# Written-out last experts, a last second matrix fetched by column halves, and a final norm shared by two engines

### Which function is being tuned?

```python
def moe(h, w_router, b_router, w1, b1, w2, b2):
    logits = hf @ w_router + b_router
    top_vals, top_idx = lax.top_k(logits, 4)
    gates = softmax(top_vals)
    combine = sum(one_hot(top_idx, 32) * gates[..., None], axis=1)
    for e in range(32):
        gu = hf @ w1[e] + b1[e]                     # (256, 2048)
        g_ = minimum(gu[:, :D_FF], 7.0)
        u_ = clip(gu[:, D_FF:], -7.0, 7.0)
        act = g_ * sigmoid(1.702 * g_) * (u_ + 1.0)
        out = out + combine[:, e:e + 1] * (act @ w2[e] + b2[e])
...
x = x + moe(rmsnorm(x, ffn_norm), ...)
return rmsnorm(x, final_norm)    # x * rsqrt(mean(x * x) + eps) * gain
```

### Which lines change?

The last group is written out on every engine. The last expert has a path of its own:

- The last chunk of its first matrix is fetched as two transfers with a semaphore each, one for each row block.
- Its second matrix lies in a new input by column halves. The first half is one chunk, the second comes in two transfers. The products of a half put the even row blocks on the lower 64 partitions and the odd ones on the upper 64, the first half in UA, the second in YT.
- Expert 30 is scattered alone, by 12 products with 64 rows, behind the first matrix of expert 31. The last scatter is four float32 products: gT2 holds the gates of expert 31 twice, so that the product with yl also adds the two partition halves. gT2 is made during expert 30.
- The gather and the bias products for an expert behind the last are left out of the main path and stand in the branch.
- The squares go in the order of the scatter's column halves. VectorE multiplies three quarters by the gain as they come; behind the factor ScalarE scales two quarters and VectorE finishes two.

```diff
+        gT2 = at("gT2", o_masks + D, SEQ)
+        yl = [at(f"yl{c}", o_masks + D + SEQ + c * HALF, HALF) for c in range(2)]
+        junk = at("junk", o_xs, TB * D).rearrange("p (b d) -> p b d", b=TB)
...
-            with sp.Fori(1, NE // GROUP) as g:
+            with sp.Fori(1, GROUPS - 1) as g:
                 load_group(0, g)
+
+            for c in range(GROUP * CHUNKS):
+                e, j, i = NE - GROUP + c // CHUNKS, c % CHUNKS, slots[c % ERING][0]
+                sp.wait_ge(chunks_used, (NE - GROUP) * STEPS + 2 * (c - ERING + 1))
+                if e < NE - 1 or j < CHUNKS - 3:
+                    chunk(e, j, place[i], chunk_loaded[i])
+                elif j == CHUNKS - 2:
+                    sp.dma_start(place[i], w2_last[0, :, :]).then_inc(chunk_loaded[i], 16)
+                else:
+                    src, loaded = (w12[e, j, :, :], tail_loaded[0]) if j == CHUNKS - 3 else (w2_last[1, :, :], tail_loaded[1])
+                    sp.dma_start(place[i][:, 0:SLOT], src[:, 0:SLOT]).then_inc(chunk_loaded[i], 16)
+                    sp.dma_start(place[i][:, SLOT:CHUNK], src[:, SLOT:CHUNK]).then_inc(loaded, 16)
...
-            for q in range(4):
-                b, half = q // 2, slice(q % 2 * HALF, (q % 2 + 1) * HALF)
-                sp.wait_ge(h_ready, 2 * TB + q + 1)
+            for b, c, ready, n in ((0, 1, out_ready, 1), (1, 1, h_ready, 2 * TB + 1),
+                                   (1, 0, out_ready, 2), (0, 0, h_ready, 2 * TB + 2)):
+                half = slice(c * HALF, (c + 1) * HALF)
+                sp.wait_ge(ready, n)
                 sp.dma_start(out[b * P:(b + 1) * P, half], hs[:, b, half]).then_inc(out_saved, 16)
             sp.wait_ge(out_saved, 16 * 4)
 
...
+                    if final and i == GROUP - 2:
+                        a.wait_ge(gT2_done, 1)
+                        nc.scalar.activation(gT2[0:SLOTS, :], YT[0:SLOTS, SEQ:2 * SEQ], ACT.Copy).then_inc(gT2_ready, 1)
+                        nc.scalar.activation(gT2[SLOTS:P, :], YT[SLOTS:P, 0:SEQ], ACT.Copy).then_inc(gT2_ready, 1)
...
+                    if final and i == GROUP - 1:
+                        break
...
-            squares(2, range(4))
+            squares(2, (0, 2, 1, 3))
+            for b in range(TB):
+                root(2, b)
+            for b, c, n in ((0, 1, 3), (1, 0, 2)):
+                half = slice(c * HALF, (c + 1) * HALF)
+                a.wait_ge(rstd_ready, 2 * 2 + b + 1)
+                a.wait_ge(scaled_ready, n)
+                nc.scalar.activation(hs[:, b, half], hs[:, b, half], ACT.Copy, scale=rstd[:, b:b + 1])                    .then_inc(out_ready, 1)
...
+                    if final and i == GROUP - 1:
+
+                        for c, bk in enumerate((UA, YT)):
+                            v.wait_ge(chunks_used, u * STEPS + KD + 2 * (c + 1))
+                            nc.vector.tensor_copy(yl[c], bk[:, :]).then_inc(y_low, 1)
+                        break
...
+            def scaled(n, q):
+
+                b, half = q // 2, slice(q % 2 * HALF, (q % 2 + 1) * HALF)
+                v.wait_ge(squares_ready, 4 * 2 + n + 1)
+                nc.vector.tensor_tensor(hs[:, b, half], YSUM[q][:, :], gfin[:, half], ALU.mult).then_inc(scaled_ready, 1)
+
+            scaled(0, 0)
+            scaled(1, 2)
+            square_sum(2, 0, 3)
+            scaled(2, 1)
             square_sum(2, 1, 4)
-            result(0, 1)
-            inverse(2, 1)
-            result(1, 0)
-            result(1, 1)
+            for b in range(TB):
+                inverse(2, b)
+            nc.vector.scalar_tensor_tensor(out=hs[:, 1, HALF:D], in0=YSUM[3][:, :], scalar=rstd[:, 1:2],
+                                           in1=gfin[:, HALF:D], op0=ALU.mult, op1=ALU.mult).then_inc(h_ready, 1)
+            v.wait_ge(scaled_ready, 1)
+            nc.vector.tensor_scalar(hs[:, 0, 0:HALF], hs[:, 0, 0:HALF], rstd[:, 0:1], None, ALU.mult).then_inc(h_ready, 1)
...
+            def scatter_even(experts):
+
+                pe.wait_ge(y_low, 2 * experts)
+                for b in range(TB):
+                    t = slice(b * P, (b + 1) * P)
+                    for c in range(2):
+                        three(YSUM[2 * b + c][:, :], gTh[lo, t], gTl[lo, t], ysh[lo, c, :], ysl[c][lo, :], False, True)
+
+            def last_expert():
+
+
+                u, c0 = NE - 1, (GROUP - 1) * CHUNKS
+                for k in range(KD):
+                    if k % 2 == 0:
+                        pair_k = loaded_chunk(GROUPS - 1, c0 + k // 2, False)
+                    if k == KD - 1:
+                        pe.wait_ge(tail_loaded[0], 16)
+                    w = pair_k[:, (k % 2) * SLOT:(k % 2 + 1) * SLOT]
+                    for bk, c in ((GA, 0), (UA, F)):
+                        for part, c1 in ((lo, c), (hi, c + HALF)):
+                            ins = mm(bk[part, :], xgT[(GROUP - 1) // 2 % 2][:, k, hi], w[:, c1:c1 + HALF],
+                                     start=False, stop=k == KD - 1)
+                    ins.then_inc(chunks_used, 1)
+                scatter_even(u)
+                pe.wait_ge(act_ready, u + 1)
+                for c in range(4):
+                    ins = nc.tensor.transpose(GA[:, c * P:(c + 1) * P], act[:, c * P:(c + 1) * P], ident)
+                ins.then_inc(actT_done, 1)
+                pe.wait_ge(actT_ready, u + 1)
+                for c, bk in enumerate((UA, YT)):
+
+                    w = loaded_chunk(GROUPS - 1, c0 + KD // 2 + c, False).rearrange("p (k n) -> p k n", k=KD)
+                    for k in range(0, KD, 2):
+                        if c and k == KD // 2:
+                            pe.wait_ge(tail_loaded[1], 16)
+                        for part, kk in ((lo, k), (hi, k + 1)):
+                            a_k = actT[:, (kk % 4) * P + (kk // 4) * SLOTS:(kk % 4) * P + (kk // 4 + 1) * SLOTS]
+                            ins = mm(bk[part, :], a_k, w[:, kk, :], start=k == 0, stop=k == KD - 2)
+                        if k % 4:
+                            ins.then_inc(chunks_used, 1)
+                pe.wait_ge(gT2_ready, 2)
+                for c in range(2):
+                    pe.wait_ge(y_low, 2 * u + c + 1)
+                    for b in range(TB):
+                        mm(YSUM[2 * b + c][:, :], gT2[:, b * P:(b + 1) * P], yl[c], start=False, stop=True,
+                           skip_group_check=True).then_inc(scattered, 1)
...
+                    if final and i == GROUP - 2:
+                        for b in range(TB):
+                            ins = nc.tensor.transpose(YT[lo, SEQ + b * P:SEQ + (b + 1) * P], gpick[:, b, hi], ident)
+                        ins.then_inc(gT2_done, 1)
...
-            with pe.Fori(1, NE // GROUP) as g:
+            with pe.Fori(1, GROUPS - 1) as g:
                 for i in range(GROUP):
                     expert(0, g, i)
-            scatter(NE)
+            for i in range(GROUP - 1):
+                expert(0, GROUPS - 1, i)
+            last_expert()
...
+        "w2_last": w2[0][NE - 1].reshape(KD, P, 2, HALF).transpose(2, 1, 0, 3).reshape(2, P, CHUNK),
```

More of the change, by code:

```diff
@@ L68 @@
 GROUP = 4
+GROUPS = NE // GROUP
 PAIRS = NE // 2
@@ L79, in hybrid_block @@
 def hybrid_block(nc, x, mix_cols, w_in, pool_w, pool_scale, w_bp, w_ba, rel_bias, w_out,
-                 ffn_norm, ffn_cols, w_router, b_router, w12, b1, b2, final_norm, consts, bucket_hot, out):
+                 ffn_norm, ffn_cols, w_router, b_router, w12, w2_last, b1, b2, final_norm, consts, bucket_hot, out):
     f32, f32r, i32 = mybir.dt.float32, mybir.dt.float32r, mybir.dt.int32
@@ L261, in hybrid_block @@
         b1_high, b1_split = sem("b1_high"), sem("b1_split")
+        tail_loaded = [sem(f"tail_loaded{i}") for i in range(2)]
+        gT2_done, gT2_ready, out_ready = sem("gT2_done"), sem("gT2_ready"), sem("out_ready")
+        scaled_ready = sem("scaled_ready")
         iota_ready = sem("iota_ready")
@@ L373, in _ @@
                 with sp.Fori(1, ROUNDS) as r:
-                    with sp.Fori(0, NE // GROUP) as g:
+                    with sp.Fori(0, GROUPS) as g:
                         load_group(r, g)
-            for q in range(4):
-                b, half = q // 2, slice(q % 2 * HALF, (q % 2 + 1) * HALF)
-                sp.wait_ge(h_ready, 2 * TB + q + 1)
+            for b, c, ready, n in ((0, 1, out_ready, 1), (1, 1, h_ready, 2 * TB + 1),
+                                   (1, 0, out_ready, 2), (0, 0, h_ready, 2 * TB + 2)):
+                half = slice(c * HALF, (c + 1) * HALF)
+                sp.wait_ge(ready, n)
                 sp.dma_start(out[b * P:(b + 1) * P, half], hs[:, b, half]).then_inc(out_saved, 16)
@@ L450, in squares @@
                         a.wait_ge(scattered, 4 * PAIRS - 3 + n)
-                    nc.scalar.activation(hs[:, b, half], YSUM[q][:, :] if i == 2 else xs[:, b, half], ACT.Square,
-                                         accum_out=sq[:, q:q + 1]).then_inc(squares_ready, 1)
-                    if i != 1 and n % 2:
```

(125 more changed lines are left out.)

### What does the profiler show before the change?

How to read it: one execution, slowest core, us unless ns; L and a number is a source line. 1 busy time by engine, 2 the same in 40 slices (tenths; PEclk the granted TensorE clock), 3 DMA queues, 4 the chain that set the end, 5 groups by cost and what they waited for, 6 DMA issues and landing times.

```text
span 1118.7 us, 12754 instructions
## 1 busy us (share of the span) xinstructions
PE 1019.7 (91%) x5014; PEld 499.6 (45%) x5014; DVE 300.9 (27%) x682; ACT 220.2 (20%) x377; POOL 17.9 (2%) x26
## 2 busy tenths in 40 slices
PE   5999999999999999998989888888889888989896
PEld 5987776434343434343434343433333333324343
DVE  4866576221212121212121212111121212111212
ACT  5555644111111111111111111110111110111112
POOL 1200020000000000000000000000000000000000
PEclk9999999999999999999999999999999999999998
DMA  9954379999999999999999999999999999999993
GB/s 348 345 189 151 113 290 389 428 408 412 427 428 426 426 428 428 426 429 427 427 428 427 429 428 425 429 427 428 428 428 427 428 426 429 429 426 429 427 426 160
DMA packets 41771, 437.17 MB, mean 391 GB/s; under 512 B 4056, under 2 KB 5264, under 8 KB 16912
## 3 DMA queue, kind: packets, MB, share of 16 engines
q1 hardware_dynamic: 40288, 431.54, 92.5%
q0 software_dynamic: 1168, 5.01, 1.1%
q10 hardware_dynamic: 288, 0.25, 0.1%
HBM read 435.73 MB, written 2.11 MB: 391 GB/s over the span
## 4 chain that ended last, share of the span: by engine, by line
PE 59%; DMA 37%; DVE 2%; issue 1%; ACT 1%; SPq 0%; DVEq 0%; ACTq 0%
DMA place<-in_w 36%; PE bank L1298 21%; PE bank L1343 13%; PE bank L1023 6%; PE bank L1025 5%; PE bank L1024 5%; PE bank L1257 3%; PE bank L1214 1%; DMA ring<-in_w_in 1%; PE bank L1324 1%; PE bank L1307 0%; PE bank L1315 0%; PE bank L1013 0%; PE bank L1149 0%; DVE hs L886 0%
## 5 line engine op out<-in xcount | busy, mean ns | idle before, releaser
L1298 PE MATMUL bank<-place,r 128*64 128x512 f32 x2048 | 458.5, 597 | 48.0 <-DMA place<-in_w 45.5
L1298 PEld LDWEIGHTS bank<-place,r 128*64 128x64 f32 x2048 | 141.4, 137 | 344.1 <-issue 271.1
L1343 PE MATMUL bank<-place,r 128*64 128x512 f32 x1024 | 226.8, 595 | 16.9 <-issue 15.3
L1343 PEld LDWEIGHTS bank<-place,r 128*64 128x64 f32 x1024 | 84.7, 137 | 140.7 <-issue 139.9
L964 DVE TENSOR_SCALAR r<-bank 128x512 f32<-128x512 f32 x32 | 22.1, 692 | 420.6 <-PE bank L1298 420.6
L980 DVE TENSOR_TENSOR ysl<-bank,ysh 64x512 fp32r<-64x512 f32 x64 | 44.1, 688 | 300.0 <-ACT ysh L650 299.0
L637 ACT ACTIVATE r<-r 128x512 f32<-128x512 f32 x32 | 20.2, 632 | 485.3 <-DVE r L964 485.3
L650 ACT ACTIVATE ysh<-bank 64x512 fp32r<-64x512 f32 x64 | 37.8, 591 | 231.9 <-PE bank L1343 231.2
L687 DVE TENSOR_TENSOR wl<-ring,wh 128x1024 fp32r<-128x1024 f32 (+1 forms) x52 | 64.1, 1242 | 46.5 <-ACT wh L470 45.8
L1257 PEld LDWEIGHTS bank<-r,hs 128*128 128x128 f32 x544 | 63.3, 192 | 14.4 <-issue 13.7
L1257 PE MATMUL bank<-r,hs 128*128 128x128 f32 x544 | 68.1, 279 | 0.0
(11 more groups left out here) (189 smaller groups left out, 686.1 us busy)
## 6 DMA issues: line engine op xcount, KB each, us to landing
place<-in_w SPq DMA_DIRECT2D x192, 2048.0 KB, 32.3
ring<-in_w_in SPq DMA_DIRECT2D x16, 1024.0 KB, 13.1
ring<-in_w_out SPq DMA_DIRECT2D x4, 1024.0 KB, 4.9
ring<-in_w_branch_pool SPq DMA_DIRECT2D x2, 1024.0 KB, 5.1
ring<-in_w_branch_attn SPq DMA_DIRECT2D x2, 1024.0 KB, 4.8
ring<-in_w_in SPq DMA_DIRECT2D x2, 768.0 KB, 10.3
xs<-in_x SPq DMA_DIRECT2D x2, 512.0 KB, 5.2
skew_dram<-row_dram POOLq DMA_DIRECT2D x1, 1024.0 KB, 8.1
```

Source lines behind the costliest of these rows:

```text
L1298: ins = mm(bk[part, :], xgT[i // 2 % 2][:, k, own], w[:, c1:c1 + HALF], start=False, stop=k == KD - 1)
L1343: ins = mm(YT[part, :], a_k, w[:, kk, c1:c1 + HALF], start=k == 0, stop=k == KD - 1)
```

### How long did it take before?

| | |
|---|---|
| median of 3 runs | 1120.09 us (1119.73 to 1120.49) |
| the profiled execution | 1120.49 us, span 1118.7 us |
| PE busy | 1019.7 us, 91% |
| VectorE, ScalarE busy | 300.9 us, 220.2 us |
| DMA | 437.17 MB, mean 391 GB/s |
| four stores of 256 KB | issue to landing 2.4 us (median), the first issued at 1113.17 us |
| chain that ended last | PE 59%, DMA 37%, VectorE 2%, ScalarE 1%, issue 1% |

### What happened to the run time?

The edit hardly moved the run time (-0.22%).

The changed kernel takes 1117.70 us (median of 19 runs, 1115.18 to 1119.77), the kernel before 1120.09 us: ratio 0.9978, 95% interval 0.9971 to 0.9984, so 2.5 us off, between 1.8 and 3.2. Measured a second time, beside the last kernels of the experiments, its ratio was 0.9983 (0.9975 to 0.9992), 1.9 us off.

The account below looks back on a forecast made before the run. Expert weight transfers set the pace until the last first-matrix chunk lands at 1090.99 us, then a chain of arithmetic. Terms 1.8 + 3.3 - 0.8 = 4.3 us off gave 1115.8 us, between 1114.0 and 1118.1.

Parts of the forecast that it names:

- a gain over 0.2%: Whole kernel: faster than the kernel before by over 0.2%, chance 0.84; 0.12 within 0.2%, 0.04 slower.
- Half of the last chunk's products behind the landing: End of the last first matrix: only half the last chunk's products remain after its weights land, 1.8 us off.
- Second matrix and activation unchanged: Last expert: activation, transposes and the second matrix's 7.10 us stay; expert 30's scatter fits under the activation.
- From the second matrix to the last result: Last scatter and results: four float32 products start at once, 6.6 us instead of 9.87, so 3.3 us off.
- The stores: After the last result: four stores issued within 1 us instead of 3, landing 3.2 us instead of 2.4, 0.8 back.
- Writing out the group moves nothing ahead of the landing: Weight stream before the last chunk lands: written-out last group changes nothing, since the stream is issued 35.34 us ahead.
- The strongest way to the other side: Low clock from the last expert's wait on: second matrix 7.1 us more, about 1123 us; called unlikely, no separate chance.

### Why the prediction came out right, and where its sum was off

Forecast were 1115.8 us and a gain of 4.3 us; measured were 1117.7 us and 2.5 us. Direction and range held, the sum was too large. Even the forecast of a gain over 0.2% is not settled: it was 0.16 to 0.29% in the first measurement, 0.08 to 0.25% in a second one. The cause of the gain is the shorter path behind the last weights: 3.4 us less in the two profiles compared here, one of the kernel before and one of the changed kernel from the second measurement. They are counted from TensorE's last wait for weights ahead of the last expert, here called the reference wait:

| stretch | before us | changed us | difference |
|---|---|---|---|
| that wait to the end of the last first matrix | 33.09 | 31.63 | -1.46 |
| to the end of the last second matrix | 11.38 | 11.34 | 0.0 |
| to the last result | 9.87 | 6.28 | -3.59 |
| to the span's end | 2.74 | 4.43 | +1.69 |
| sum | 57.08 | 53.68 | -3.40 |

- **Half of the last chunk's products behind the landing, 1.8 us forecast: 1.46 us.** The last chunk but one lands 24.5 us behind the reference wait, and the two chunks' products take 7.1 us, so they end at 31.6 however early the last half lands. TensorE itself was no earlier: it had worked without a pause since the start of the second matrix of the expert before, and went from one chunk to the next. The bound moved from the transfers to TensorE. With whole transfers put back in place of the split ones the last chunk was waited for until 29.4 us, as before.
- **Second matrix and activation unchanged: right** (0.0). The scatter of expert 30 fitted beside the activation.
- **From the second matrix to the last result, 3.3 us forecast: 3.6 us.** Before, 2.1 us went by between the second matrix and the scatter (the split, with TensorE idle for 1.7 us), then the twelve products took about 4.6 us, and 3.1 us more led to the last result. Now four float32 products start at once and take 3.65 us, and 2.6 us follow. Part of what the new form saves is the clock: before, the granted clock was 0.50 (1.2 GHz) from 1108.5 to 1111.9 us, behind the idle stretch; now it is 1.00 (2.4 GHz). With that gap filled in the kernel before, by two products whose result nobody reads, the clock stayed at 1.00 and the first to the twelfth start took 2.62 us in place of 4.22. The Trainium skill, TensorE: Matmul & The Clock Gate, Part 1, says that a gate halves the clock of an engine that has been idle; the windows agree, 0.50 behind the gap and 1.00 with it filled. But an idle stretch does not always lower it: with all groups written out TensorE once waited 2.83 us in the weight stream, and the clock stayed at 1.00.
- **The stores, 0.8 us back forecast: 1.7 to 1.9 us back.** This term was mis-sized by about 1 us, the largest error. Forecast were four stores issued within 1 us that share bandwidth; in fact one of the issues held the issuing engine for 1.3 to 1.5 us (0.35 is usual), and the four went out over 2.3 to 2.5 us. In the changed kernel's profile from the first measurement the second issue began at 1113.03 us, a 16 KB fetch of instructions ran from 1113.20 to 1114.15, and that issue ended at 1114.52. The same holds in all eight profiles with a lengthened issue, of 0.76 to 1.68 us: the issue ends 0.30 to 0.39 us behind the end of the fetch beside it, about as long as a whole issue usually takes. In the ninth, of the kernel before with only its last group written out, the fetch was over at 1114.52, just ahead of the second issue at 1114.56, and all four issues took 0.33 to 0.35 us. In the kernel before the fetch fell for the most part into the pause between two stores and the longest issue took 0.76 us. So it looks as if the issuing engine waits there for its own code; no run took the fetch away, and the cause is argued, not shown. The filled gap shows how strong the effect is: in its profile the last result came 1.24 us earlier, an issue took 1.24 us, and the kernel's time hardly changed (ratio 0.9998). With the stores issued by two engines one issue still took 1.68 us, and nothing was won.
- **Writing out the group moves nothing ahead of the landing: this step failed.** Between 500 and 1000 us the loop fetched no code; with all groups written out 16 fetches of 16 KB came in there, over the same DMA engines as the weights. In the loop the waits for the weights repeat every 58.83 us. In written-out code some of them ended 1.0 to 1.5 us late, and the stream stayed behind by as much: a slip. Between 530 us and the reference wait, eight profiles hold 64 such intervals without one of these fetches, all of 58.83 to 58.85 us. All profiles together hold 18 with two fetches each, and four of these are 1.0 to 1.5 us longer; the fifth slip lies behind the reference wait, again with a fetch inside. With six more groups written out the kernel was 3.6 us slower than the changed one, with 3.0 us of slips in its profile; that is 0.6 us for each group, and the last group written out alone, with nothing else of the change, cost 0.8 us (-0.2 to 1.8). The profiled execution of the changed kernel in the first measurement had a slip of 1.1 us in its last group (its last chunk but one was used 25.66 us behind the reference wait, where 24.53 is the rule), which is part of why it is the slowest of 19. The Trainium skill, Runtime: NRT & Kernel Launch, Instruction fetch mechanics, says that code comes in 16 KiB blocks and that crossing a block is mostly hidden. The block size agrees (22 packets, 0.36 MB). The cost was hidden in most fetches here, and not in those with a slip.

Sum: -3.4 us of the tail and +0.6 us for one written-out group are -2.8 us; measured 2.5 us (1.8 to 3.2) and 1.9 us (0.9 to 2.8). The -3.4 come from one profile of each kernel, not taken side by side. That the forecast lay within its range owes something to luck: it left out the cost of the written-out group and put the stores too low, both to the same side, and only the width of the range (4.1 us) took that in. The strongest way to the other side, a clock at 1.2 GHz from the last expert on, did not occur: it stayed at 1.00 through the last scatter.

What stays open: why only some fetches delay the stream, and which of a group's fetches do: with one or two groups written out, three of six profiles have a slip and three have none, while the two of kernels with the loop have none.

### What carries over to other kernels?

Behind the last weights, look for idle time of TensorE ahead of its last products: closing it saves the gap and can keep the clock at 2.4 GHz for what follows, but follow the saving to the last store before counting it. When a kernel runs at the pace of one stream, written-out code comes in over the same DMA engines and cost some 0.6 us for each group of four experts here: write out only what must differ. And when the transfers of the last chunk are cut, ask when TensorE is done with the chunk ahead of it, since that becomes the bound.

### What was not expected of the hardware?

- The stream's position differs between executions of the same code, and then holds: the reference wait ended at 1061.42 us in one profile of the changed kernel, and at 1063.02 in the other, with no slip ahead of either. In the loop waits repeat 58.83 us apart to within 0.02 us over hundreds of us. A slip of 1.0 to 1.5 us in written-out code is kept.
- A slip is as long as one and a half to two and a half rows of 16 KB on one engine (a chunk of 128 such rows takes 4.9 us on 16 engines, 0.61 us a row), though the fetch itself is one such packet, which took 1.0 to 1.1 us with a slip and without one.
- The granted clock went from 1.00 to 0.50 behind 1.7 us of idle TensorE, in the last stretch of a kernel that had held 1.00 for over 1,000 us; with the gap filled it did not move, and neither did it behind 2.83 us of waiting in the middle of the weight stream.
- From the issue of the first of the four stores of 256 KB to the end of the span it took 5.0 to 5.9 us in all kernels but one, and 6.6 us in the one with the filled gap, whether the last result was ready 2.5 or 5.0 us ahead of the end.
- A long issue of a store ends 0.30 to 0.39 us behind the end of a 16 KB instruction fetch, in eight profiles of eight that have one.
